# Order of the expert-row gathers and the places they land in: one U and one V in turn, against four U and four V in turn with a table of places

**Trace summary.** One profiled execution on the slowest core, in us unless ns is written; L12 is line 12 of the kernel. 1 busy time (PEld: TensorE's weight loads), 2 busy tenths in 40 slices (PEclk: granted clock), 3 DMA queues, 4 the chain that ended last, 5 costly groups with the idle time before them and its releaser, 6 DMA issues.

```text
span 2215.8 us, 22237 instructions
## 1 busy us (share of the span) xinstructions
PE 1360.5 (61%) x6926; PEld 795.6 (36%) x6926; DVE 1196.3 (54%) x2874; ACT 406.1 (18%) x1229; POOL 1107.6 (50%) x1225
## 2 busy tenths in 40 slices
PE   7997777999987678877477633333333333333344
PEld 5885544778876445544144300000000000000011
DVE  2104324521128986556775766866866766866511
ACT  2213222530012220201122111011011011111000
POOL 0003520000005555556666777777777777777774
PEclk9998989899998889888688865556555656566568
DMA  7213652125439999999999999999999999999997
GB/s 213 77 63 104 167 162 89 46 67 164 146 111 369 363 352 395 396 395 367 393 401 399 404 401 401 405 407 406 406 404 405 406 396 401 409 395 409 396 410 310
DMA packets 269164, 687.35 MB, mean 310 GB/s; under 512 B 36039, under 2 KB 119912, under 8 KB 269039
## 3 DMA queue, kind: packets, MB, share of 16 engines
q0 software_dynamic: 161792, 579.94, 66.9%
q1 hardware_dynamic: 107255, 106.00, 15.0%
HBM read 681.84 MB, written 4.18 MB: 310 GB/s over the span
## 4 chain that ended last, share of the span: by engine, by line
DMA 34%; PE 31%; DVE 11%; POOL 9%; issue 7%; SPq 5%; DVEq 2%; ACT 1%; POOLq 0%; ACTq 0%
PE bank L676 20%; DMA arena<-in_peer_v_dram,arena 14%; DMA arena<-in_peer_u_dram,arena 14%; POOL arena L641 9%; PE bank L1152 7%; DVE arena L1904 6%; DVEq L1813 2%; PE bank L672 2%; SPq L512 1%; SPq L516 1%; SPq L513 1%; DMA arena<-in_x_sample_dram 1%; DMA arena<-in_w_pool_out_dram 1%; DMA arena<-in_w_x_out_dram 1%; DMA arena<-in_w_mla_out_dram 1%
## 5 line engine op out<-in xcount | busy, mean ns | idle before, releaser
L1152 PE MATMUL bank<-arena 128*32 128x512 f32 x2176 | 438.7, 948 | 716.1 <-DMA arena<-in_peer_v_dram,arena 716.0
L1904 DVE CUSTOM_DVE_ANT_0 arena<-arena,bank 128x1024 f32<-128x1024 f32 x544 | 654.0, 1220 | 355.8 <-DMA arena<-in_peer_u_dram,arena 340.8
L641 POOL DMA_INDIRECT arena<-in_peer_u_dram,arena x544 | 520.4, 957 | 580.6 <-DVE arena L1850 362.6
L676 PE MATMUL bank<-arena 128*128 128x256 f32 (+7 forms) x2940 | 710.3, 400 | 63.3 <-DVE arena L1782 23.7
L641 POOL DMA_INDIRECT arena<-in_peer_v_dram,arena x544 | 517.0, 950 | 272.5 <-PE bank L1152 138.6
L676 PEld LDWEIGHTS bank<-arena 128*128 128x128 f32 (+2 forms) x2940 | 546.6, 195 | 237.3 <-issue 81.5
L1152 PEld LDWEIGHTS bank<-arena 128*32 128x32 f32 x2176 | 87.7, 147 | 1033.6 <-issue 1033.2
L1186 ACT ACTIVATE arena<-bank 128x256 f32<-128x256 f32 (+12 forms) x322 | 125.5, 419 | 461.4 <-PE bank L1139 158.8
L672 PE MATMUL bank<-arena 128*128 128x128 f32 (+4 forms) x766 | 120.7, 306 | 58.8 <-DMA arena<-in_cache_k_rope_dram 17.5
L633 POOL DMA_DIRECT2D arena<-in_cache_kv_latent_dram x64 | 34.5, 539 | 227.8 <-issue 227.8
L672 PEld LDWEIGHTS bank<-arena 128*128 128x128 f32 (+4 forms) x766 | 101.5, 159 | 93.6 <-issue 47.8
(11 more groups left out here) (158 smaller groups left out, 832.6 us busy)
## 6 DMA issues: line engine op xcount, KB each, us to landing
arena<-in_w_in_dram SPq DMA_DIRECT2D x30, 1024.0 KB, 7.0
arena<-in_w_peer_q_dram SPq DMA_DIRECT2D x16, 1024.0 KB, 15.7
arena<-in_peer_u_dram,arena POOLq DMA_INDIRECT x544, 6.7
arena<-in_peer_v_dram,arena POOLq DMA_INDIRECT x544, 6.5
arena<-in_cache_kv_latent_dram POOLq DMA_DIRECT2D x64, 128.0 KB, 2.4
arena<-in_cache_kv_latent_dram SPq DMA_DIRECT2D x64, 128.0 KB, 2.2
arena<-in_w_o_dram SPq DMA_DIRECT2D x8, 1024.0 KB, 10.5
arena<-in_cache_mem_k_dram SPq DMA_DIRECT2D x8, 512.0 KB, 4.2
```

Of the source, the lines that this page charges most:

```text
L641: pool.indirect_dma_start(out=ring[s % RING], out_offset=None, in_=table[0], in_offset=IndirectOffsetOnAxis(ap=ix, axis=0)).then_inc(land[ ...
L676: last = pe.matmul(dst, lhs(k), rhs(k), start=(k == 0), stop=(k == n - 1))
L1152: last = pe.matmul(bank[32 * j:32 * j + 32, c], zw[:, n % 2, QW // 4 * j + m], ring[at_slot[j] % RING][:, c * 512:(c + 1) * 512], start=(f ...
L1904: dve.tensor_tensor_reduce(ring[s % RING], ring[s % RING], h_dot, 1.0, 0.0, ALU.mult, ALU.add, act_a[:, n % 2, k:k + 1]).then_inc(u_free, 1)
```

**Old kernel.**

| what | value |
|---|---|
| median of 3 executions | 2219.64 us (2217.96 to 2220.02) |
| the profiled execution, its own time | 2217.5 us |
| its span in the profile | 2215.8 us |
| busy: TensorE, VectorE, GpSimd, ScalarE | 61%, 54%, 50%, 18% |
| gathers | 544 of U, 544 of V; mean 957 and 950 ns on GpSimd |
| products by VectorE (line 1904) | 544, mean 1220 ns |
| moved by the gathers' queue | 579.94 MB, 66.9% of the 16 DMA engines' span |

**Task.**

```python
def chunk(args):                      # 128 tokens, 8 heads x 16 picks each
    hc, ic, gc = args
    a = jax.nn.gelu(jnp.einsum('cd,ckd->ck', hc, peer_u[ic]), approximate=False)
    return jnp.einsum('ck,ckd->cd', gc * a, peer_v[ic])
...
y = h + peer_ffn(rmsnorm(h, lp['ffn_norm']), lp)
```

**Change tried.** The order becomes four U gathers and four V gathers in turn. The ring has 20 places, of which the first 14 are used up to place 400 of the order and all from there, after a wait for the last of the projections in the background. Which ring place an entry uses is no longer s % RING: a table is computed when the program is built, which gives each entry the place that a simple model has free first (a U row 8 entries after its issue, a V row 10 entries after the last of its four). The samples' quarter and the four column groups of TensorE in `weigh` stay.

```diff
-RING = 14
+RING = 20
+EARLY = 14
+LATE_FROM = 400
...
     for n in range(2, QUARTERS):
-        for e in range(QW):
-            out += [("u", n, e), ("v", n - 2, e)]
+        for m in range(0, QW, 4):
+            out += [("u", n, m + j) for j in range(4)] + [("v", n - 2, m + j) for j in range(4)]
...
+def assign_slots():
+
+    ready, last, uses = [0] * RING, [None] * RING, [0] * RING
+    slot_of, turn_of, before = [], [], []
+    for s, (kind, n, e) in enumerate(ORDER):
+        usable = EARLY if s < LATE_FROM else RING
+        i = min(range(usable), key=lambda k: (ready[k], k))
+        slot_of.append(i)
+        turn_of.append(uses[i])
+        before.append(last[i])
+        ready[i] = s + 8 if kind == "u" else PLACE["v", n, e | 3] + 10
+        last[i], uses[i] = s, uses[i] + 1
+    return slot_of, turn_of, before
+
+
+SLOT, TURN, BEFORE = assign_slots()
...
-        ring = [at(127 + 4 * i, [D]) for i in range(9)] + [at(187 + 4 * i, [D]) for i in range(RING - 9)]
+        ring = [at(127 + 4 * i, [D]) for i in range(9)] + [at(187 + 4 * i, [D]) for i in range(5)]
+        ring += [at(163 + 4 * i, [D]) for i in range(RING - EARLY)]
...
-                if s >= RING:
-                    was, pn, pe = ORDER[s - RING]
+                if s == LATE_FROM:
+                    pool.wait_ge(pq_mm, 2 * QJ)
+                if BEFORE[s] is not None:
+                    was, pn, pe = ORDER[BEFORE[s]]
...
-                dve.wait_ge(land[s % RING], land0[s % RING] + 16 * (s // RING + 1))
-                dve.tensor_tensor_reduce(ring[s % RING], ring[s % RING], h_dot, 1.0, 0.0, ALU.mult, ALU.add,
+                dve.wait_ge(land[SLOT[s]], land0[SLOT[s]] + 16 * (TURN[s] + 1))
+                dve.tensor_tensor_reduce(ring[SLOT[s]], ring[SLOT[s]], h_dot, 1.0, 0.0, ALU.mult, ALU.add,
```

More of the change, by code:

```diff
@@ L640, in gather @@
             def gather(s, table, ix):
-                pool.indirect_dma_start(out=ring[s % RING], out_offset=None, in_=table[0],
-                                        in_offset=IndirectOffsetOnAxis(ap=ix, axis=0)).then_inc(land[s % RING], 16)
+                pool.indirect_dma_start(out=ring[SLOT[s]], out_offset=None, in_=table[0],
+                                        in_offset=IndirectOffsetOnAxis(ap=ix, axis=0)).then_inc(land[SLOT[s]], 16)
             for s, (kind, n, e) in enumerate(ORDER):
@@ L1147, in weigh @@
                 for s in at_slot:
-                    pe.wait_ge(land[s % RING], land0[s % RING] + 16 * (s // RING + 1))
+                    pe.wait_ge(land[SLOT[s]], land0[SLOT[s]] + 16 * (TURN[s] + 1))
                 first, final = (n % 4 == 0, n % 4 == 3) if n < QUARTERS - 1 else (True, True)
@@ L1152, in weigh @@
                         last = pe.matmul(bank[32 * j:32 * j + 32, c], zw[:, n % 2, QW // 4 * j + m],
-                                         ring[at_slot[j] % RING][:, c * 512:(c + 1) * 512],
+                                         ring[SLOT[at_slot[j]]][:, c * 512:(c + 1) * 512],
                                          start=(first and m == 0), stop=(final and m == QW // 4 - 1))
```

**Forecast.** The prediction took the DMA engines as the bound, with only gaps to win: about 20 us plus about 6 us, some 25 us, of which about half, 13 us, returns, giving 2206 us, 8 times in 10 between 2190 and 2221.

**Effect.** Run time stayed within half a per cent, up by 0.26%.

The kernel became slower. The median is 2223.69 us (2220.59 to 2225.87, 12 executions) against 2219.61 us (2215.31 to 2220.51, 12 executions) before; the ratio is 1.0026 with a 95% interval of 1.0018 to 1.0034, so about 4 us or a quarter of a per cent. The profiled execution has a span of 2222.7 us against 2215.8 us. Of these 6.9 us, 2.4 us lie ahead of the first gather (669.7 us against 667.3 us), where nothing was changed; the rest, 4.5 us, lies in the gather stage and behind it.

The account below looks back on a forecast made before the run.

Parts of the forecast that it names:

- GpSimd waits for TensorE's weighing: In the gathers: 138.6 us of waiting in 105 gathers, 43.7 us of it between 1400 and 2100 us, expected nearly to vanish.
- GpSimd's wait for VectorE: In the gathers, 1400 to 2100 us: 33.8 us of waiting, expected nearly to vanish as GpSimd runs ahead through VectorE's picks.
- each gather is 0.02 us too long: Over 960 gathers between first V and last U: 1.30 us each against 1.28 us for the last 64, about 20 us.
- the forecast 13 us: Gather stage: about half of some 25 us of gaps comes back, as most waits are hidden behind queued transfers.
- Places held long make the gaps: Gather ring: one and one, the first of four V rows is held long; fours hold it about three entries less.
- six more places help: From entry 400 on: six more ring places let GpSimd run ahead through VectorE's picks; no separate size given.
- From 1000 to 1100 us the engines move 377 GB/s: In the gathers: 377 GB/s against 401 in the next 100 us, about 6 us more to be had.
- The other side: Up to 1300 us: bunched VectorE and TensorE background work holds U places, gathers stall, end about 2228 us; slower had 0.14.

**Why the prediction was wrong.**

The forecast was 2206 us, 13 us faster; 2223.69 us was measured, 4 us slower.

The main cause of the measured outcome: between entries 64 and 400 the table takes 76 of 176 U places back after only 10 entries, where s % 14 took all of them back after 14. While the merge and the projections run in VectorE's background, VectorE once stops for 11.2 us between two products, near 1080 us. With the table and the fours GpSimd then waited 9.28 us for the place of the product behind the stop, the DMA engines ran dry (10 and 4 GB/s from 1088 to 1092 us, against 408 and 420 before), and 6.5 us were lost in 12 gathers, 5.2 us in a second trace of the same kernel. With s % 14 put back for the first 400 entries alone, fours and 20 places kept, VectorE stopped for the same 11.2 us, that wait was 3.36 us, nothing was lost in those 12 gathers, and the kernel took 2216.2 us beside 2218.7 us for the kernel before. The change itself, measured a second time, took 2223.0 us beside 2217.1 us for the kernel before.

Point by point:

- GpSimd waits for TensorE's weighing, and in fours this nearly vanishes. The wait did vanish, from 138.6 to 6.3 us, but not by the fours alone: from 667 to 1200 us it was 73.9 us before, 41.4 us with the fours and s % 14 up to entry 400, and 0.6 us with the table and U and V one and one.
- GpSimd's wait for VectorE was expected to go too. This step failed: it rose from 89.6 to 180.4 us. The forecast put what the table does to U places at nothing, and that is where the kernel became slower.
- Between the first V and the last U gather each gather is 0.02 us too long, about 20 us in all, because the last 64 are issued 1.28 us apart. This step failed too, and most of the forecast 13 us rested on it. The spacing of issues was taken for the pace of the transfers. Those last 64 gathers of the kernel before *complete* 84.3 us apart, 1.32 us each; the issues ran ahead of the transfers, and the median time from issue to landing was 10.3 us for the last 12 of them, against 6.3 us for the V gathers between 1400 and 2100 us. From entry 400 to the end the last completions come 1.307 us apart before and 1.301 us after: 3.8 us came back there.
- Places held long make the gaps, and six more places help. Right only in so far as 3.8 us came back late; the six places had no part in it, since with 14 places to the end the same stretch took 892.9 us, against 894.1 us with 20 and 897.9 us before. With 20 places it is one DMA engine of the 16 that sets the 1.30 us. With the deep ring the other 15 run ahead of it, and the profile shows more GB/s on the way, but each gather counts as landed only with its 16th share. For 14 places, where the last two shares land 0.3 to 1.6 us apart on average, it is not shown. At the end the 15 are done and one goes on alone, as these windows of the kernel after show (the last two numbers are the DMA share and the GB/s):

```profile
2196.00:2198.00 2.00, 1.67 (x8) 0.46 (x12) 0.00 (x0) 0.00 (x0) 0.00 (x0) 0.50 1.02 408
...
2200.00:2202.00 2.00, 0.59 (x8) 0.34 (x12) 0.00 (x0) 0.00 (x0) 0.00 (x0) 1.00 0.49 199
2202.00:2204.00 2.00, 1.33 (x15) 0.16 (x4) 0.00 (x0) 0.00 (x0) 0.00 (x0) 1.00 0.09 35
2204.00:2206.00 2.00, 0.00 (x0) 0.00 (x0) 0.00 (x0) 0.00 (x0) 0.00 (x0) 0.97 0.07 27
...
2208.00:2210.00 2.00, 1.73 (x12) 0.23 (x4) 0.00 (x0) 0.00 (x0) 0.00 (x0) 0.68 0.07 27
```

  27 GB/s is about a sixteenth of 410 GB/s, and TensorE waits for it until 2211.4 us. The packets of this tail come one behind the other, eight of 4 KB and one of 4 bytes in turn, which is one engine's share of each gather. With 14 places to the end there is no such tail:

```profile
2202.00:2204.00 2.00, 2.00 (x12) 0.64 (x16) 0.00 (x0) 0.00 (x0) 0.00 (x0) 0.50 0.88 352
2204.00:2206.00 2.00, 1.23 (x8) 0.00 (x0) 0.00 (x0) 0.00 (x0) 0.00 (x0) 0.83 0.25 102
2206.00:2208.00 2.00, 0.99 (x12) 0.47 (x16) 0.00 (x0) 0.00 (x0) 0.00 (x0) 1.00 0.01 4
```

- From 1000 to 1100 us the engines move 377 GB/s, about 6 us more to be had. Nothing came of it; that stretch became worse, 351 GB/s.
- The other side was named, at 2228 us: background work in larger bunches, U places held, stalls up to 1300 us. The stalls came there, and the end lay nearer to it than to the forecast. But the bunches were given as the cause. They lengthen VectorE's stop near 1080 us from 8.7 to 11.2 us, and with s % 14 that cost nothing in the gathers behind it; with the stop made 8.7 us again under the table, the 12 gathers still took 20.1 us against 16.1. That the end lay near 2228 us is thus in part luck. What was missing is the table: in a ring of the same 14 places it takes most V places back after 16 entries and pays for it with U places after 10, and its guess that a U row is used 8 entries after its issue has no room for such a stop.

What stays open: of the loss by entry 400, some 2 us stay with s % 14 and fours (2.5 us behind at entry 400, against 0.9 us with one and one), most of it near 1000 us, where VectorE waits 20 us and more for a load of the background in the kernels before and after. Whether that part belongs to the fours was not taken apart. Nor was it found why the change with 14 places to the end is nearer to the kernel before (ratio 1.0009) than the change (1.0026).

**What to carry to other kernels.**

A ring's table of places moves slack from one kind of entry to another; before it is changed, list for each kind how many entries later its place is given back, and hold that against the long stops of the engine that frees it, not against its mean. The sum of an engine's waits does not price them: 121.9 us with the table and U and V one and one cost nothing in the stretch where 123.5 us went with the loss; ask whether the transfers run dry meanwhile. The spacing of issues is not the pace of the transfers; take the completions, and the last of each transfer's shares, to see what a deeper queue can win. GB/s that rise while the end does not move can mean, as here, that some DMA engines run ahead of the one that everybody waits for.

**What the runs showed of the hardware that was not expected.**

One of the 16 shares of each gather comes late, and with enough places in flight the distance grows: in the kernel after, the 16th completion of a gather comes on average 2.2 us behind the 15th for entries 384 to 511, 6.3 us for entries 640 to 767 and 9.2 us for entries 896 to 1023; it is 8.3 us for the last gather, and the pace of whole gathers is 1.30 us for 512 KB throughout. With 14 places the average distance in these stretches stays at 0.3 to 1.6 us (0.3 in the kernel before, 1.5 to 1.6 with the change and 14 places), and the pace is nearly the same (1.307 and 1.300 us). That the other 15 are in the end held back by the ring's places, given back only after the last share, is inferred. In the tail the late engine goes alone, and there one share takes 1.25 us: eight packets of 4 KB that start 0.156 us apart. The Trainium skill, "DMA: Bandwidth & Descriptors", section "Latency and other measured facts", says that two of the 16 engines are usually slower than the others in traces, as a guess because GpSimd's descriptor rings lie behind the same memory ports; the trace agrees that there is a slow engine for GpSimd's gathers, last by 8.3 us at the end, but it shows one and not two: the 15th completion of the last gather comes 0.1 us behind the 14th. The trace does not name the engine, and the cause was not tried. The same page, section "Why a DMA increments its semaphore by 16 and not by 1", states that the engines finish independently and only the full 16 means that all data have landed; the 8.3 us between the 15th and the 16th completion of the last gather show what that can hide.
